# Summing the squares of four norms on TensorE instead of GpSimd in a two-layer decoder trunk

**Trace summary.** How to read it: one execution, slowest core, us unless ns; L and a number is a source line. 1 busy time by engine, 2 the same in 40 slices (tenths; PEclk the granted TensorE clock), 3 DMA queues, 4 the chain that set the end, 5 groups by cost and what they waited for, 6 DMA issues and landing times.

```text
span 2543.7 us, 34857 instructions; the slowest of 8 cores (2528.7 to 2543.7 us)
## 1 busy us (share of the span) xinstructions
PE 2337.0 (92%) x11315; PEld 1057.9 (42%) x11315; DVE 1362.1 (54%) x2519; ACT 946.1 (37%) x1428; POOL 382.4 (15%) x504
## 2 busy tenths in 40 slices
PE   2899999996776999999999999999998998999997
PEld 0344444442332444444444444444443443444446
DVE  4598238317777843283347316177366684265115
ACT  2535124316325532152233315345176454342111
POOL 0000213030000300430132021000200000211111
PEclk9999999997888999999999999999999999999998
DMA  9855775662221666756766646855558565459532
GB/s 251 183 134 148 142 161 129 138 112 36 48 41 34 121 146 153 136 125 149 144 130 133 144 74 116 172 109 113 117 121 199 108 133 116 62 113 187 101 60 76
DMA packets 141312, 312.55 MB, mean 123 GB/s; under 512 B 53824, under 2 KB 56256, under 8 KB 141136
## 3 DMA queue, kind: packets, MB, share of 16 engines
q0 software_dynamic: 50400, 161.67, 39.8%
q1 hardware_dynamic: 90736, 148.67, 19.0%
HBM read 441.74 MB, written 32.29 MB: 186 GB/s over the span
## 4 chain that ended last, share of the span: by engine, by line
PE 71%; DVE 12%; DMA 5%; issue 4%; ACT 4%; SPq 3%; DVEq 0%; POOL 0%; ACTq 0%; POOLq 0%
PE ps L380 71%; DVE xT_sb L396 4%; SPq L424 3%; DMA ring<-ada_r 3%; DVE Ureg L396 2%; DVE Yreg L401 1%; DVE HB L396 1%; DMA Yd_scr<-xT_sb 1%; ACT L391 1%; DVE Yreg L396 1%; ACT rstd L391 1%; DVE consts L907 1%; DVE Ureg L401 1%; ACT Ureg L391 1%; DVE ring L499 0%
## 5 line engine op out<-in xcount | busy, mean ns | idle before, releaser
L380 PE MATMUL ps<-HA,ring 128*128 128x512 bf16 x3584 | 816.0, 384 | 65.8 <-DMA ring<-win_r 21.7
L380 PE MATMUL ps<-HB,ring 128*128 128x512 bf16 x3072 | 679.6, 380 | 7.6 <-DVE Ureg L396 4.6
L380 PE MATMUL ps<-Ureg,ring 128*128 128x512 bf16 x2720 | 618.3, 384 | 22.4 <-DVE Ureg L396 17.5
L380 PEld LDWEIGHTS ps<-HA,ring 128*128 128x128 bf16 x3584 | 346.4, 99 | 500.8 <-issue 108.5
L391 ACT ACTIVATE Ureg<-ps 128x512 bf16<-128x512 f32 (+1 forms) x416 | 245.7, 594 | 606.7 <-PE ps L380 561.8
L396 DVE TENSOR_TENSOR Ureg<-ps,Ureg 128x512 bf16<-128x512 f32 (+1 forms) x384 | 263.5, 688 | 356.0 <-PE ps L380 276.5
L380 PEld LDWEIGHTS ps<-HB,ring 128*128 128x128 bf16 x3072 | 298.9, 98 | 371.6 <-issue 18.2
L380 PEld LDWEIGHTS ps<-Ureg,ring 128*128 128x128 bf16 x2720 | 265.7, 99 | 350.3 <-issue 46.7
L391 ACT ACTIVATE Yreg<-ps 128x512 f32<-128x512 f32 (+2 forms) x200 | 115.6, 580 | 539.7 <-PE ps L380 537.3
L396 DVE TENSOR_TENSOR sqt<-ps,Yreg 128x512 bf16<-128x512 f32 (+1 forms) x153 | 101.4, 666 | 351.7 <-ACT Yreg L391 336.4
L499 DVE SCALAR_TENSOR_TENSOR ring<-ring,cond 128x1024 f32<-128x1024 f32 x128 | 160.1, 1251 | 197.3 <-DMA ring<-ada_r 196.3
(11 more groups left out here) (100 smaller groups left out, 1232.1 us busy)
## 6 DMA issues: line engine op xcount, KB each, us to landing
ring<-win_r POOLq DMA_DIRECT2D x176, 512.0 KB, 6.3
ring<-ada_r SPq DMA_DIRECT2D x128, 512.0 KB, 5.3
ring<-wout_r POOLq DMA_DIRECT2D x112, 352.0 KB, 5.0
xT_sb<-xT SPq DMA_DIRECT2D x32, 256.0 KB, 10.7
Xs_scr<-xT_sb SPq DMA_DIRECT2D x16, 512.0 KB, 7.7
ring<-glu_r POOLq DMA_DIRECT2D x16, 512.0 KB, 6.2
xT_sb<-Xs_scr SPq DMA_DIRECT2D x16, 512.0 KB, 6.2
outT<-xT_sb SPq DMA_DIRECT2D x24, 256.0 KB, 5.3
```

What stands on the lines that cost most here:

```text
L380: P.op("pe", lambda e: e.matmul(o.ap, l.ap, r.ap, start=start, stop=stop), reads=keys(l, r), writes=keys(o), cost=max(0.8 * l.n, r.n / 2.4 ...
```

**Old kernel.**

- time, median of 3 runs: 2539.68 us (2534.94 to 2830.55)
- profiled execution: 2545.69 us, span of its slowest core 2543.7 us
- TensorE busy: 2337.0 us, 92% of the span, 11315 matmuls
- VectorE, ScalarE, GpSimd busy: 54%, 37%, 15%
- chain that ended last: PE 71%, DVE 12%, DMA 5%, issue 4%, ACT 4%
- granted clock of TensorE: 0.968 to 0.972 by core

**Computes.**

```python
def rmsnorm(x, g):
    xf = x.astype(F32)
    y = xf * lax.rsqrt(jnp.mean(xf * xf, axis=-1, keepdims=True) + EPS)
    return (y * g.astype(F32)).astype(x.dtype)

def sublayer(x, fn, mod_k, g_pre, g_post, res_weight):
    shift, scale, gate = mod_k[:, 0, None, :], mod_k[:, 1, None, :], mod_k[:, 2, None, :]
    h = rmsnorm(x, g_pre) * (1.0 + scale) + shift
    y = rmsnorm(fn(h), g_post)
    return x + res_weight * gate * y

def swiglu(h, w_in, w_out):
    a, b = jnp.split(h @ w_in, 2, axis=-1)
    return (jax.nn.silu(a) * b) @ w_out
```

**Modification.** The list of input norms that use the GpSimd sums becomes empty. It held the norms (sub-layer, part) (1, 0), (2, 1), (3, 0) and (3, 1): one in front of the first mixer and three in front of feed-forward units. The list of output norms stays.

```diff
-        PRE_CHAIN = ((1, 0), (2, 1), (3, 0), (3, 1))
+        PRE_CHAIN = ()
         POST_CHAIN = ((0, 0), (0, 1), (2, 0), (2, 1), (3, 0), (3, 1), (5, 1))
```

**Estimate beforehand.** The prediction took TensorE, busy 92% of the span, to bound the kernel. It added 10 us for matmuls and 5 for waits, less 3 given back: 12 us on 2539.7, so 2551 us, range 2538 to 2566.

**Effect.** About level: a run takes 0.27% less time than it did.

The changed kernel takes 2531.68 us in the median (13 runs, 2529.26 to 2536.93) against 2539.68 us for the kernel before (9 runs, 2534.94 to 2543.90). Its ratio to the kernel before is 0.9973, with a 95% interval of 0.9963 to 0.9983: faster by 0.27%, or 6.9 us of 2540. Runs in which the cores of one die lag behind at a lower clock are left out of all times and ratios here.

A forecast was written before the change was run, and what follows sets the result against it.

The forecast's parts named there:

- The matmuls' price: Four norms, two halves each: 48 more matmuls on busy TensorE at 0.214 us each, adding 10.3 us.
- The wait for squares: Each added matmul in the four norms must come just after its square: 0.12 us each, some 5 us more for 48.
- The step that failed: Around the first norm, VectorE without GpSimd's company may work faster and shrink TensorE's waits, idle only 3.2 us: minus 3 us.
- A row that the prediction used as proof of slack: Among feed-forward matmuls TensorE runs 187 matmuls in 40 us without a gap, while VectorE is free half the time.
- On no path that sets the end: The 48 removed GpSimd additions, 70.3 us of GpSimd time, were said to lie on no path that sets the end.
- The stated way to the other side: GpSimd sums hold up norms before mixer and next feed-forward unit, TensorE idle 23 us (780 to 900 us); end near 2527 us.

**Why the prediction was wrong.**

The forecast was 2551 us, 12 us slower than before; the measured median is 2531.68 us, 6.9 us faster. The main cause of the outcome: the 48 GpSimd additions in the four changed norms made VectorE wait, and TensorE stood still behind VectorE. VectorE's operations that read two tiles in SBUF, the gated scaling of a sub-layer's outcome and its addition to the input, took 926 and 810 ns in the mean with the additions and take 746 and 690 ns without them. The removal of the additions took 15.8 us of TensorE's waits away between 300 and 1420 us, more than the 48 added matmuls cost (8 to 11 us). With the order of the queues before kept and the additions cut to 64 of 512 columns the kernel took 2524.8 and 2526.7 us, against 2541.5 us; with the changed kernel's order kept and 48 full additions put back that nobody reads, it lost 18.8 us.

- **The matmuls' price was about right.** The forecast was 48 x 0.214 = 10.3 us. Issuing each of the added matmuls twice cost 7.9 us, and the changed kernel lies 9 us above the kernel with the short additions (0.9973 against 0.9938 of the kernel before). Timed in one profiled execution of each kernel, between the same two ScalarE instructions near 355 and 1500 us, the two differences are 11.0 and 9.8 us in the mean of the eight cores.
- **The wait for squares was not there.** The forecast added 5 us, from a stretch where TensorE waits 0.12 us for ScalarE at each such matmul (48 of them make 5.6). Measured is nothing: TensorE waited 20.7 us for the squares of input norms between 300 and 1420 us before, and 20.5 us after with 48 more of them, none of it around the four norms. In the run with 48 full additions put back it was 39.7 us: these waits come where VectorE is late with the tile that is squared, and the change itself removed what made it late in these norms.
- **The step that failed: "in that window TensorE idles for only 3.2 us, so I give back 3 us".** The mechanism, a VectorE that works faster without GpSimd beside it, was named, but sized from the first of the four changed norms alone (390 to 440 us) and then taken for the whole. The kernel before shows the same gap at each norm; TensorE is busy for 46.77 us of 390 to 440, 46.85 of 860 to 910, 45.33 of 1100 to 1150 and 47.16 of 1320 to 1370 us, and for 50.00 us in each of these stretches after the change. These four gaps alone make 13.9 us, all waits from 300 to 1420 us 15.8 us. A row that the prediction used as proof of slack, 40 us without a gap and VectorE free half the time, lay between two norms. The term should have been 16 in place of 3, and the sum 10 + 0 - 16 = -6 us. Between the two ScalarE instructions the short additions saved 19.2 us, so that even 16 is rather low; there the sum is 10 + 0 - 19 = -9 us, and the change measured -9.4.
- **"On no path that sets the end" was a premise that hid it.** The forecast wrote off the 70.3 us of GpSimd time with these words. The chain of work that ended last does give GpSimd 0%, but a VectorE instruction that is held up by GpSimd stands in the profile as a long VectorE instruction and not as a wait for GpSimd.
- **The stated way to the other side had the direction, but not the main mechanism.** It had the sums, as something that the norms wait for, hold up a stretch where TensorE idles (780 to 900 us), with an end near 2527 us. Before the change TensorE waited 0.8 us for sums and ScalarE 5.0 us at the ends of the norms, so at most some 6 of the 15.8 us can lie there (an estimate from these waits), and with full additions put back that nobody reads a loss is there all the same; most of the idle time in that stretch is still there after the change (TensorE is busy for 103.59 of its 120 us, 97.14 before).

How the additions reach TensorE is seen at single instructions: a gated scaling that VectorE starts behind a running GpSimd addition takes 1.65 us instead of 0.75, a residual addition 1.46 instead of 0.69, and the feed-forward unit's product behind them in VectorE's queue comes late to empty the PSUM bank that TensorE needs next. ScalarE's SiLU, which empties the other bank, comes late as well: ScalarE's squares wait for the residual additions (95.8 us before, 32.4 after), so the end of the norm, which stands before the SiLU in its queue, begins late, and there ScalarE also waits for the last sum. TensorE's waits for product and SiLU fell by 7.7 and 6.6 us. The product reads one operand from SBUF and one from PSUM and keeps its 0.69 us before and after, and in the runs with short additions and with additions that nobody reads. The Trainium skill, SBUF — State Buffer, section "Who interferes with whom", says that a VectorE instruction with two inputs in SBUF contends with a GpSimd instruction that reads SBUF, that one with at most one SBUF input (outside VectorE's 2-port modes) does not, and that the later of the two blocks. This trace agrees: 926 against 746 ns in the mean for the first kind, 687 against 690 ns for the second. By the same rule the stretch should have been searched, before the forecast, for VectorE groups with a longest time above their median (1647 against 746 ns for the gated scaling). No run tells apart whether it is the reads or the writes of the additions that VectorE waits for.

**What to carry to other kernels.**

Work that is moved to an idle GpSimd is not free when VectorE is full at the same moment: compare the shortest, median and longest time of VectorE's groups that read two SBUF tiles in the stretch where GpSimd is active. A longest time of twice the median, as here (1647 against 746 ns), is the sign; the price is what TensorE's waits make of it. When a helper engine's work is taken away, sum the bottleneck's waits over every stretch where that work ran, not over one of them. To tell a slow neighbour from a better order, keep the queues' order fixed and change only the length of the neighbour's instructions, then put instructions of the old length back with no reader.

**What the runs showed that was not expected.**

- 48 full additions cost more where TensorE takes the squares one by one (18.8 us in time, with 19.2 us more of waiting for squares) than where it takes sums (some 16 us, mostly waits for PSUM banks). The program's scheduler placed the matmuls of sums as if they came 4000 ns behind their input, those of squares 700 ns, which fits, but no run varied that distance.
- The GpSimd additions vary in length as well: 1150 ns at the shortest, 1394 in the median and 1945 at the longest for those of 512 columns in the kernel before, and 294, 574 and 1295 ns for those of 64 columns. It looks as if GpSimd were held up by VectorE in its turn, but no run shows these additions without VectorE beside them.
- With additions of 603 ns in the mean instead of 1461 ns, the gated scaling's longest time falls from 1647 to 796 ns and its mean to 754 ns, almost what it is without any (746 ns).
